# Sending six of 368 expert weight parts as nine transfers by partitions

## What was changed

Six parts, at the places 60, 110, 160, 210, 260 and 310 of the stream, are issued as eight transfers of 8 partitions (partitions 0 to 63) and one of 64 partitions (64 to 127). Each of the nine adds 16 to the part's semaphore, and the counts that SyncE and TensorE wait for (`landed`) are summed over the pieces. The other 362 parts are issued as before, and no byte and no address changes.

```diff
+LEAN = (60, 110, 160, 210, 260, 310)
...
+        def pieces(n):
+
+            return [slice(0, P)] if n not in LEAN else [slice(8 * a, 8 * a + 8) for a in range(8)] + [slice(P // 2, P)]
+
+        def landed(n):
+
+            r = n % RAWS
+            return 16 * (landed_before[r] + sum(len(pieces(m)) for m in range(r, n + 1, RAWS)))
...
-            def weights(dst, s, e):
+            def weights(dst, s, e, rows=slice(0, P)):
...
-                    return sp.dma_start(dst[:, 0:4 * WIDE[c]], src[:, n, :])
+                    return sp.dma_start(dst[rows, 0:4 * WIDE[c]], src[rows, n, :])
...
-                return sp.dma_start(dst.rearrange("p (b c) -> p b c", c=D), src[:, 2 * n:2 * n + 2, :])
+                return sp.dma_start(dst[rows, :].rearrange("p (b c) -> p b c", c=D), src[rows, 2 * n:2 * n + 2, :])
...
                 if n >= RAWS:
-                    sp.wait_ge(part_full[n % RAWS], 16 * (landed_before[n % RAWS] + n // RAWS))
+                    sp.wait_ge(part_full[n % RAWS], landed(n - RAWS))
...
-                weights(ring_part(n), s, expert[p]).then_inc(part_full[n % RAWS], 16)
+                for rows in pieces(n):
+                    weights(ring_part(n), s, expert[p], rows).then_inc(part_full[n % RAWS], 16)
...
             def arrived_part(n):
 
-                r = n % RAWS
-                pe.wait_ge(part_full[r], 16 * (landed_before[r] + n // RAWS + 1))
+                pe.wait_ge(part_full[n % RAWS], landed(n))
                 return ring_part(n)
```

## The program it belongs to

```python
D_MODEL, SEQ, N_EXPERTS, TOP_K, D_FF_EXPERT = 1024, 256, 8, 2, 3584

def swiglu(xn, w_gu, w_down):
    gate, up = jnp.split(xn @ w_gu, 2, axis=-1)
    return (jax.nn.silu(gate) * up) @ w_down

def moe_swiglu(xn, w_router, w_gu, w_down):
    logits = (xn @ w_router).astype(jnp.float32)
    vals, idx = lax.top_k(logits, TOP_K)
    ...
    for e in range(N_EXPERTS):
        out = out + combine[..., e:e + 1] * swiglu(xn, w_gu[e], w_down[e])
    return out
```

## Where the time went without the edit

| | us |
|---|---|
| median of 3 timed runs | 1398.01 |
| lowest, highest | 1391.96, 1399.33 |
| span of the profiled execution | 1395.3 |
| PE busy (matmuls) | 1342.5 (96%) |
| DVE, ACT, POOL busy | 456.2, 290.3, 55.0 |

### Its profile

The page is one execution under the profiler, slowest core; times in us unless marked ns, Lnnn a source line. Parts: engine busy times, 40 slices in busy tenths (PEclk is TensorE's granted clock), DMA queues, the critical chain, the costliest instruction groups (busy, mean ns, idle before and its releaser), DMA issues.

```text
span 1395.3 us, 31041 instructions
## 1 busy us (share of the span) xinstructions
PE 1342.5 (96%) x13775; PEld 782.4 (56%) x13775; DVE 456.2 (33%) x716; ACT 290.3 (21%) x537; POOL 55.0 (4%) x92
## 2 busy tenths in 40 slices
PE   6999999999999899999999999999999999999986
PEld 6988778888777554434544354345345434335533
DVE  5789745554665854302000110110120011010011
ACT  4845344443653531000000000000000000000000
POOL 1100100000012000000000000000000000000010
PEclk9999999999999999999999999999999999999999
DMA  9433395546600936899999999999999999999994
GB/s 363 178 121 120 113 310 181 181 151 180 190 3 1 360 108 255 310 415 420 419 419 417 420 419 417 420 419 417 420 420 415 417 420 420 420 415 419 419 419 195
DMA packets 109789, 437.01 MB, mean 313 GB/s; under 512 B 10597, under 2 KB 37262, under 8 KB 78930
## 3 DMA queue, kind: packets, MB, share of 16 engines
q1 hardware_dynamic: 104680, 428.90, 78.0%
q0 software_dynamic: 2016, 5.66, 1.0%
q10 hardware_dynamic: 2954, 0.40, 0.2%
HBM read 431.26 MB, written 3.68 MB: 312 GB/s over the span
## 4 chain that ended last, share of the span: by engine, by line
PE 84%; DVE 6%; DMA 5%; SPq 2%; POOL 1%; issue 1%; ACT 0%; DVEq 0%; ACTq 0%
PE bank L2564 37%; PE bank L2571 16%; PE bank L2157 9%; PE bank L2174 4%; PE bank L2068 3%; PE bank L2029 2%; DMA ring<-in_moe_w_down 2%; PE bank L2421 2%; DMA ring<-in_moe_w_gu 2%; PE bank L2051 2%; SPq L684 2%; PE bank L2243 2%; PE bank L2545 1%; PE bank L2101 1%; DMA ring<-in_hgrn_w_in 1%
## 5 line engine op out<-in xcount | busy, mean ns | idle before, releaser
L2564 PE MATMUL bank<-ring,xT 128*32 128x384 f32 (+1 forms) x4720 | 446.3, 537 | 0.5 <-DMA ring<-in_moe_w_gu 0.5
L2564 PEld LDWEIGHTS bank<-ring,xT 128*32 128x32 f32 x4720 | 158.0, 110 | 280.8 <-issue 277.2
L2571 PE MATMUL bank<-ring,arena 128*32 128x256 f32 x4080 | 225.5, 379 | 8.5 <-DMA ring<-in_moe_w_down 8.5
L1919 DVE TENSOR_TENSOR arena<-arena,bank 128x384 f32<-128x384 f32 (+1 forms) x44 | 26.2, 594 | 625.9 <-PE bank L2564 625.9
L2571 PEld LDWEIGHTS bank<-ring,arena 128*32 128x32 f32 x4080 | 134.3, 110 | 99.0 <-DMA ring<-in_moe_w_down 16.8
L1396 DVE TENSOR_TENSOR ring_lo<-ring,f_whi 128x1024 fp32r<-128x1024 f32 x66 | 80.6, 1225 | 74.5 <-ACT f_whi L981 74.5
L1195 ACT ACTIVATE arena<-bank 128x384 f32<-128x384 f32 (+1 forms) x44 | 23.9, 544 | 377.3 <-PE bank L2564 377.3
L1201 ACT ACTIVATE arena<-bank 128x256 f32<-128x256 f32 x21 | 8.1, 385 | 416.2 <-PE bank L2571 415.6
L2564 PE MATMUL bank<-arena,xT 128*32 128x512 f32 (+1 forms) x912 | 90.8, 547 | 0.0
L981 ACT ACTIVATE f_whi<-ring 128x1024 fp32r<-128x1024 f32 x66 | 69.8, 1062 | 78.4 <-PE bank L2157 48.1
L2564 PEld LDWEIGHTS bank<-arena,xT 128*32 128x32 f32 x912 | 30.6, 110 | 56.2 <-issue 55.6
(11 more groups left out here) (331 smaller groups left out, 1361.6 us busy)
## 6 DMA issues: line engine op xcount, KB each, us to landing
ring<-in_moe_w_gu SPq DMA_DIRECT2D x104, 1024.0 KB, 26.0
ring<-in_moe_w_down SPq DMA_DIRECT2D x92, 1024.0 KB, 26.5
ring<-in_moe_w_gu SPq DMA_DIRECT2D x112, 768.0 KB, 22.4
arena<-in_moe_w_gu SPq DMA_DIRECT2D x24, 1024.0 KB, 26.2
ring<-in_ffn_w_gu SPq DMA_DIRECT2D x22, 1024.0 KB, 7.8
arena<-in_moe_w_down SPq DMA_DIRECT2D x20, 1024.0 KB, 27.2
ring<-in_hgrn_w_in SPq DMA_DIRECT2D x16, 1024.0 KB, 15.1
arena<-in_moe_w_gu SPq DMA_DIRECT2D x16, 768.0 KB, 22.1
```

What stands on the lines that cost most here:

```text
L2564: last = mm(bank[32 * j:32 * j + 32, b, 0:WIDE[c]], m_xt[:, x, g, k, :], w[:, WIDE[c] * j:WIDE[c] * j + WIDE[c]], start=k == 0, stop=k == ...
L2571: last = mm(bank[32 * j:32 * j + 32, y, 0:256], x[:, b, :], w[:, b % 2, 256 * j:256 * j + 256], start=c == 0 and b == 0, stop=c == 1 and b ...
```

## A guess before measuring

The prediction took the kernel, where the change acts, to be bound by the rate at which weights arrive, about 419 GB/s. Counting 5.5 of 7.5 us shifted, 1398 - 5.5 = 1392.5 us, range 1384 to 1401 us.

## On the chip

The kernel now needs 3.3% more time.

| | before | after |
|---|---|---|
| median of the timed runs, us | 1396.04 (1391.96 to 1399.33, 4 runs) | 1442.22 (1440.20 to 1445.65, 4 runs) |
| span of the profiled execution, us | 1395.3 | 1438.3 (its own time: 1440.20) |
| PE busy, us | 1342.5 | 1357.0 |

The ratio is 1.0327, with a 95% interval of 1.0305 to 1.0349: the kernel is 46 us slower. The forecast was 1392.5 us.

The account below looks back on a forecast made before the run.

Parts of the forecast that it names:

- the stream of weights sets the end of this kernel: At the kernel's end: the last part lands 31.51 us after its issue at 1351.28 us; only 1.98 us of matmuls follow.
- some engines end late: In the last slice, 1360.5 to 1380 us: 284 instead of 419 GB/s, as some engines have finished while others still work.
- a perfect balance could give 6 to 9 us: At the stream's end: 6.3 us of engine time lost on average, with later idling some 6 to 9 us, the most winnable.
- the 48 added issues hide behind queued work: In issuing the six parts: 48 more issues at 0.33 us each, hidden behind 31 us of queued work.
- a piece of eight partitions occupies eight engines: In the added transfers: each partition's row travels whole, so a transfer of eight rows occupies eight engines at most.
- The sum for the shifted rows: Over six parts: 24 rows, 7.5 us, move off one half of the engines onto the other.
- the price of a row: In the weight stream: at 419 / 16 = 26.2 GB/s for each engine, a row of 8 KB is 0.31 us.
- a gain of 5.5 us: At the stream's end: 5.5 of the 7.5 us shifted between engines counted as time saved.
- late engines get the additional rows, 1405 us: At the stream's end: late engines get the added rows, the end goes back by up to 7 us; slower 0.14.

## Afterwards

### Why the prediction was wrong

The main cause: transfers that write only neighbouring partitions, 64 or eight of them, slow the whole stream around them, and the six changed parts lose 6.3 us each in this way (38 us / 6). In the first such stretch all sixteen engines stay busy, yet the 8 KB packets take 0.64 us instead of 0.32 and 210 instead of 418 GB/s arrive. The stream of weights sets the end, so this goes into the time: 38 of the 43 us that the profiled span grew are these dents.

The runs isolate it. Sending the six parts as two transfers, to partitions 0 to 63 and 64 to 127, took 1441.4 us, the same as the change, although nothing narrower than 64 was sent: 44 us for twelve transfers. The same two transfers to the even and to the odd partitions took 1396.8 us, and two transfers cut by columns 1397.5 us, against 1397.0 us for the kernel before. And destinations 0 to 63 and 64 to 127 with the even and odd rows as sources took 1441.9 us, in one run. So it is where the transfers write, not what they read, nor that a part goes as two. By what mechanism is open (see the end of this section).

Step by step:

- That the stream of weights sets the end of this kernel agrees with the trace, before and after: the last transfer and 1.98 us of matmuls on it stand at the end of both chains.
- That some engines end late, and that a perfect balance could give 6 to 9 us, agrees with it too: before, the DMA share stands near one half for some 12 us of the drain, and the missing share sums to 8.5 us.
- That the 48 added issues hide behind queued work agrees with the trace: the engines hold packets all through the first slow stretch (DMA share 1.02), so they do not lack for issues. And with only six added issues, in two halves, the kernel is as slow.
- That a piece of eight partitions occupies eight engines agrees with the counts: 48 pieces brought 10981 - 10597 = 384 additional packets below 512 B, eight completions a piece. The Trainium skill says so too: in "DMA: Bandwidth & Descriptors", section "Why a DMA increments its semaphore by 16 and not by 1", the number of engines is the largest one up to 16 that divides the slowest dimension (not of size 1) of both sides of the transfer.
- The sum for the shifted rows, 24 of 0.31 us or 7.5 us, took all six parts as 1 MB. Two of them are of 768 KB with rows of 6 KB, which makes it 6.9 us; that is not what decided.
- The step that failed is the price of a row: "a row of 8 KB is 0.31 us", from 26.2 GB/s for each engine, taken for the pieces and their neighbours in the stream without a term for where they write. That rate was measured on transfers to 128 partitions, and none of the transfers that the change adds is of that kind. In the stretch of the first changed part a row took 0.64 us on average, rows of ordinary parts among them. So in place of a gain of 5.5 us there was a loss of 46 us, and the way in which the kernel was said to become slower (late engines get the additional rows, 1405 us) was another one and too small by 37 us.
- Whether the balance itself was mended cannot be read cleanly. The half-share shelf of the drain is gone after the change, but about two engines run on alone at 45 to 59 GB/s, and the missing share grew to 12.8 us. With two halves, where the sixteen engines should have equal counts of rows, the shelf is shorter too: the last four windows of 4 us run at 248, 180, 53 and 27 GB/s. That suggests that the dents themselves shift the engines against each other; no run shows it by itself.

The Trainium skill has a rule that bears on this: in "SBUF — State Buffer", section "Door 1: The DMA port swizzle (why `[64,N]` ≈ `[32,N]`)", partitions 64 to 127 are said to reach only eight of sixteen ports, and by its table eight neighbours such as 0 to 7 reach two. The trace agrees with half the rate in the first dent: 210 GB/s, half of 418, though ordinary parts are among these bytes. Taken alone the rule prices a transfer of 512 KB (the largest of them; two of the six are of 384 KB) at some 1.25 us more, an estimate from half the rate; the measured 3.7 us, the average of twelve, decides.

Of the parts of the change: eight pieces that take every fourth partition instead of eight neighbours, with the transfer of 64 left in, took 1429.5 us, 12.7 us less than the change; so the neighbours in the pieces cost that much. The six transfers to the upper 64 partitions, at 3.7 us each, would be 22 us of the remaining 32. That sum supposes that the prices add, which was not tried; nor were the pieces run without the transfer of 64. What is left, some 10 us, would lie near the 6.9 us of rows that the eight engines carry in addition, or come from the number of pieces; both are only argued. Open also is why the slowdown reaches ordinary parts and costs three times what halving one transfer would: the records name no engine and no partition for a packet. So two mechanisms stay: a transfer to 64 neighbours may be confined to half of the ways into on-chip memory, or its engines may write where other engines write in ordinary parts. The even and odd partitions avoid the first, and may avoid the second too. Other sets of 64, such as 0 to 31 with 64 to 95, were not tried.

### What to carry to other kernels

In a stream at its full rate, price a transfer by the partitions that it writes, not by its bytes alone: cut along columns or by every other partition a part costs the same as whole, while transfers to 64 neighbouring partitions cost 3.7 us apiece here. When the DMA share stays full while GB/s drops, look at time per packet (share x engines x window / packets): it tells slower packets from missing requests. Shifting work between engines was worth at most 8.5 us here, so one such side effect is enough to lose it several times over.

### What the runs showed of the hardware

- A transfer of 384 or 512 KB to 64 neighbouring partitions cost 3.7 us more on average (twelve of them, in pairs) in a stream of 419 GB/s, in which 512 KB take 1.25 us; the same bytes to 64 even or odd partitions cost nothing that could be measured (ratio 1.0004, 0.9992 to 1.0017).
- In the change, the first slow stretch lasts about 10 us and the second some 14 us, each for a part of 1 MB. In the first, packets take 0.64 instead of 0.32 us on average, with all sixteen engines busy, and more rows are slow (225 of 253) than the part has (128).
- The undisturbed stream drains unevenly: about eight engines finish some 12 us ahead of the other eight (DMA share 0.60, 0.55, 0.51 in three windows of 4 us).
